# Weight units of a three-branch decoder kernel rounded and subtracted as one instruction instead of two

## The chip, the cores and the metric
The kernel runs on one core of one Trainium2 chip. The metric is the device time of one execution in microseconds (us), the median of three runs. The engines are TensorE (PE for its matmuls, PEld for its weight loads), VectorE (DVE), ScalarE (ACT), GpSimd (POOL) and SyncE (SP, here a queue of DMAs). L12 is line 12 of the kernel.

## The reference
Two layers on 256 tokens of width 1024, all in float32. Each layer is a feed-forward block, a mixer and a second feed-forward block:

```
x = x + 0.5 * swiglu(rms_norm(x, ffn1_norm), gate, up, down)     # D_FF = 2816
h = rms_norm(x, mix_norm)
a_q, a_ckv, ..., c_gate, merge_gate = split(h @ w_in)            # 5852 columns
y_a = sparse attention (index scores, top 64 keys of a query)
y_b = causal pooling over windows of 2, 4, 8, 16
y_c = compressed + selected + sliding-window attention, gated
merged = sum over a, b, c of sigmoid(g) * (y @ proj)
x = x + merged @ w_out
x = x + 0.5 * swiglu(rms_norm(x, ffn2_norm), gate, up, down)
```

After the last layer comes a final rms_norm. The work is dominated by the large weights: gate, up, down, w_in, the three projections and w_out.

## The kernel before
**Products in three terms.** TensorE multiplies in the format fp32r, which keeps fewer bits than float32. So each float32 operand is written as a rounded part (hi) and the rest (lo), and `mm3` (L1453 to L1455) makes one product out of three matmuls: hi x hi, hi x lo, lo x hi.

**Units.** The weights come from DRAM as a stream of 198 units of 128 x 2048 float32 (1 MB), 99 per layer: 33 for the first feed-forward block, 33 for the mixer, 33 for the second. A unit passes through a ring of three slots:
1. SyncE loads it into `raw[s]` when the rounding and the subtraction of the unit three before have been counted (`load_next`).
2. ScalarE rounds `raw` into `whi` (`split`, `split_in_loop`, instructions at L580), once the unit is there and TensorE has finished with the unit that had the slot before (`unit_used`).
3. VectorE computes `wlo = raw - whi` (L961), once `hi_done` says that the rounding is finished.
4. TensorE waits for `lo_done` before the first matmul of each half of the unit, and runs 24 matmuls of 512 columns on it: four blocks of weights, three terms each, for two tiles of 128 tokens.

Steps 2 and 3 are done in two parts of 1024 columns (`PARTS = 2`), each with its own instruction and count, so VectorE can subtract the first half while ScalarE rounds the second, and TensorE can use the first half while VectorE subtracts the second. `part_value` turns a unit and a part into the count to wait for.

**Order.** Every engine runs its own list of instructions in a fixed order written out by hand; an engine that waits holds up all that is behind it in its list.

**Feed-forward blocks.** 11 steps of 256 hidden columns, most of them in a loop over i. Per step: two units of gate and up weights into the banks G0 and G1 (token tile 0, then 1; the second unit is first needed 12 matmuls after the first), and one unit of down weights into the four banks of `ACC`. VectorE and ScalarE make the SwiGLU of one step (L1062, L1063), VectorE turns it (16 transposes, L1074), and both split it, while TensorE works on the next step. At the end of a block TensorE turns the last h itself (L1551, in the very last block L1587, one token tile at a time), x is updated (L1101), x is transposed for the next stage (`lift`, L1469), and the next norm is computed.

**Mixer.** Unit 0 and 22 units in pairs (`chunk`) give z and the merge gates; pair c is units 2c-1 and 2c. Between the chunks stand the index scores, top-k rounds, and from chunk 6 on eleven batches of attention: scores on TensorE (`batch_scores`), mask and maximum on VectorE (`mask_and_max`, L1210), exponentials on ScalarE (`exps`, L766), weighting and turning on VectorE (`weigh`, L1225 to L1238), values on TensorE. The units 12 to 24 are rounded and subtracted between those steps. Units 23 to 28 are the projections, with the gating of the branches on VectorE, and units 29 to 32 are w_out, with the update of x at L1387. The two parts of units 25 to 29 are subtracted apart, with gating between them.

**The opening of layer 0** treats units 0 to 2 by hand, in quarters and halves.

Of the kernel before, what the change touches and what calls it, by code (L numbers as in the profile page):

```python
# [24 lines left out]
F32 = mybir.dt.float32  # L25
F32R = mybir.dt.float32r
I32 = mybir.dt.int32
ALU = mybir.AluOpType
ACT = mybir.ActivationFunctionType
# [20 lines left out]
RING = 3  # L50
CREDIT = RING
PARTS = 2
# [5 lines left out]
LAYER_UNITS = 2 * FFN_UNITS + MIX_UNITS  # L58
# [67 lines left out]
def trunk(nc, x_in, pos_in, stream, small_in, w1_in, const_in, final_in, out):  # L126
    ctx = ExitStack()
    with ctx:
        def sb(name, shape, dt=F32):
            return ctx.enter_context(nc.sbuf_tensor(name, shape, dt))  # L130

        def sem(name):
            return ctx.enter_context(nc.semaphore(name))
# [3 lines left out]
        raw = [sb(f"raw{i}", [P, UNIT]) for i in range(RING)]  # L137
        whi = [sb(f"whi{i}", [P, UNIT], F32R) for i in range(RING)]
        wlo = [sb(f"wlo{i}", [P, UNIT], F32R) for i in range(RING)]
# [87 lines left out]
        hi_done = sem("hi_done")  # L227
        lo_done = sem("lo_done")
# [117 lines left out]
        def part_value(n, part, base=0):  # L346

            return base * PARTS + (n * PARTS + part + 1 + CREDIT * PARTS)
# [228 lines left out]
        def _(act):  # L577
            def round_part(s, part):
                c = slice(part * PART, (part + 1) * PART)
                act.activation(whi[s][:, c], raw[s][:, c], ACT.Copy).then_inc(hi_done, 1)  # L580

            def round_unit(s):
                for part in range(PARTS):
                    round_part(s, part)

            def split(l, at, u):
                n = at + u
                s = n % RING

                act.wait_ge(raw_in[s], (l * (LAYER_UNITS // RING) + n // RING + 1) * 16)  # L590

                act.wait_ge(unit_used, l * LAYER_UNITS + (n + 1))
                round_unit(s)

            def split_in_loop(l, i, at, u):

                n = at + u
                s = n % RING
                act.wait_ge(raw_in[s], (l * (LAYER_UNITS // RING) + i + n // RING + 1) * 16)
                act.wait_ge(unit_used, l * LAYER_UNITS + i * RING + (n + 1))  # L600
                round_unit(s)

            def lift(l, which, tok, halves=range(2)):
                v = lift_of(l, which)
# [21 lines left out]
            def ffn(l, occ):  # L626
                o = l * 2 + occ
                at = occ * (FFN_UNITS + MIX_UNITS)
                if l == 0 and occ == 0:
                    act.wait_ge(unit_used, 1)  # L630
                    lift(l, 0, 0, [0])
                    act.wait_ge(first_part_in, 16)
                    act.activation(whi[0][:, 0:512], raw[0][:, 0:512], ACT.Copy).then_inc(first_hi_done, 1)
                    act.activation(whi[0][:, 512:PART], raw[0][:, 512:PART], ACT.Copy).then_inc(hi_done, 1)
                    act.wait_ge(raw_in[0], 16)
                    round_part(0, 1)
                    lift(l, 0, 0, [1])
                    split(l, at, 1)
                    lift(l, 0, 1, [0])
                    square(lift_of(l, 0), 1)  # L640
                    lift(l, 0, 1, [1])
                    act.wait_ge(raw_in[2], 16)
                    act.wait_ge(unit_used, 3)
                    round_part(2, 0)
                    act.wait_ge(small_in_sem, 16)
# [27 lines left out]
                else:  # L673
# [5 lines left out]
                    if l == L - 1:  # L679

                        act.wait_ge(x_up, 12 * L)
                        act.dma_start(gain, final_in.partition_broadcast(P)).then_inc(final_in_sem, 16)
                split(l, at, 3)
                swish(o * FI, 1, l * LAYER_UNITS + (at + 1))
                split(l, at, 4)
                round_h(o * FI + 1, 0, by_dve)
                with act.Fori(1, FI - 1) as i:
                    g = o * FI + i
                    swish(g, 0, None)
                    split_in_loop(l, i, at, 2)  # L690
                    swish(g, 1, l * LAYER_UNITS + i * RING + at)
                    split_in_loop(l, i, at, 3)
                    split_in_loop(l, i, at, 4)
                    round_h(g + 1, 0, by_dve)
# [248 lines left out]
        def _(dve):  # L943
            steps = Steps(dve, dve_step)

            def split(l, at, u, *parts):
                n = at + u
                for part in parts or range(PARTS):

                    dve.wait_ge(hi_done, part_value(n, part, l * LAYER_UNITS))  # L950
                    subtract_hi(n % RING, part)

            def split_in_loop(l, i, at, u):
                n = at + u
                for part in range(PARTS):
                    dve.wait_ge(hi_done, part_value(n, part, l * LAYER_UNITS + i * RING))
                    subtract_hi(n % RING, part)

            def subtract_hi(s, part):
                c = slice(part * PART, (part + 1) * PART)  # L960
                dve.tensor_tensor(  # L961
                    wlo[s][:, c], raw[s][:, c], whi[s][:, c].bitcast(F32), ALU.subtract
                ).then_inc(lo_done, 1)
# [1073 lines left out]
```

## Time and profile before

| | |
|---|---|
| median of 3 runs | 1187.15 us (1187.13 to 1187.31) |
| the profiled execution's own time | 1187.4 us |
| its span, first to last instruction | 1185.6 us |
| TensorE matmuls busy | 1175.6 us, 99% of the span |
| TensorE weight loads busy | 967.1 us, 82% |
| VectorE busy | 978.5 us, 83% |
| ScalarE busy | 614.8 us, 52% |
| GpSimd busy | 74.8 us, 6% |
| mean granted clock of TensorE | 0.999 of full speed |
| a unit's load, issue to landing | 4.7 us (median of 200) |

Busy times come from one profiled execution. Matmuls are pipelined, so a busy TensorE is not one at its peak, and its pace is better seen in the starts of its weight loads. In the timeline, neighbouring instructions of one form are merged into one row with their count, and the bracket at the end of a row gives the idle time of the engine before it and what ended it.

### The profile page before, as it was taken

The page shows a single profiled execution, that of the slowest core. Times are in us where ns is not written, and L with a number is a line of the kernel's source. Part 1 is how long each engine was busy: PE and PEld are TensorE (multiplying, and loading weights), DVE is VectorE, ACT ScalarE, POOL GpSimd, SP SyncE. Part 2 cuts the span into 40 slices and gives each one's busy share as a digit, 9 for nine tenths or more (in the row PEclk, how much of TensorE's full clock was granted, in tenths as well). Part 3 has the DMA queues.
Part 4 walks back from the last instruction along what each step waited for, and adds up shares of the span by engine and source line. Part 5 has one row for each costly group of instructions (what it writes and reads, how often), then busy time and mean ns, then how long its engine had stood idle before and what let it go on. Part 6 is the DMA issues. An engine that isn't in the chain of part 4 may idle for free.

```text
span 1185.6 us, 18902 instructions
## 1 busy us (share of the span) xinstructions
PE 1175.6 (99%) x6446; PEld 967.1 (82%) x6446; DVE 978.5 (83%) x2108; ACT 614.8 (52%) x1043; POOL 74.8 (6%) x151
## 2 busy tenths in 40 slices
PE   9999999999999999999999999999999999999997
PEld 7888888887778888888888888888877888888886
DVE  8988887588878698888798898775889696988886
ACT  5544446556654454444464444465566545444443
POOL 5300000420000000000000000024100000000000
PEclk9999999999999999999999999999999999999999
DMA  9654554553445465455565556545543554655553
GB/s 376 233 203 177 185 203 152 189 176 116 148 175 177 178 220 193 180 201 186 204 231 196 208 181 212 185 150 184 166 152 110 201 188 158 229 191 198 212 177 142
DMA packets 37143, 223.53 MB, mean 189 GB/s; under 512 B 6752, under 2 KB 9440, under 8 KB 11232
## 3 DMA queue, kind: packets, MB, share of 16 engines
q1 hardware_dynamic: 35360, 216.36, 51.4%
q10 hardware_dynamic: 1696, 6.43, 1.6%
q8 instruction: 35, 0.57, 0.2%
q14 instruction: 20, 0.16, 0.0%
q0 software_dynamic: 32, 0.00, 0.0%
HBM read 218.58 MB, written 1.05 MB: 185 GB/s over the span
## 4 chain that ended last, share of the span: by engine, by line
PE 87%; DVE 8%; ACT 2%; issue 2%; DVEq 0%; ACTq 0%
PE G L1453 21%; PE G L1455 21%; PE G L1454 21%; PE SC L1453 3%; PE SC L1455 3%; PE SC L1454 3%; PE TO L1453 3%; PE TO L1455 3%; PE TO L1454 3%; DVE wlo L961 3%; ACT probs L766 2%; DVE sm L1210 1%; DVE probs L1237 1%; PE TO L1469 1%; PE TO L1743 1%
## 5 line engine op out<-in xcount | busy, mean ns | idle before, releaser
L961 DVE TENSOR_TENSOR wlo<-raw,whi 128x1024 fp32r<-128x1024 f32 x393 | 466.6, 1227 | 113.8 <-ACT whi L580 111.7
L580 ACT ACTIVATE whi<-raw 128x1024 fp32r<-128x1024 f32 x395 | 396.1, 1053 | 266.2 <-PE G L1455 148.4
L1453 PE MATMUL G<-whi,xhi 128*128 128x512 f32 x1184 | 463.8, 392 | 1.5 <-DVE wlo L1029 0.7
L1455 PE MATMUL G<-whi,xlo 128*128 128x512 f32 x1184 | 457.5, 386 | 0.0
L1454 PE MATMUL G<-wlo,xhi 128*128 128x512 f32 x1184 | 457.4, 386 | 0.0
L1453 PEld LDWEIGHTS G<-whi,xhi 128*128 128x128 f32 x1184 | 222.4, 188 | 55.7 <-issue 7.3
L1455 PEld LDWEIGHTS G<-whi,xlo 128*128 128x128 f32 x1184 | 222.4, 188 | 45.8
L1454 PEld LDWEIGHTS G<-wlo,xhi 128*128 128x128 f32 x1184 | 222.6, 188 | 42.8
L1074 DVE STREAM_TRANSPOSE shared_q<-shared_q 32x128 f32<-32x128 f32 x640 | 193.4, 302 | 8.3
L652 ACT ACTIVATE shared_q<-G,stat 128x256 f32<-128x256 f32 x88 | 41.8, 475 | 77.8 <-PE G L1455 74.0
L1453 PE MATMUL TO<-whi,ybhi 128*128 128x512 f32 x176 | 69.0, 392 | 0.0
L1453 PE MATMUL SC<-whi,ybhi 128*128 128x512 f32 x176 | 68.7, 390 | 0.0
L1455 PE MATMUL TO<-whi,yblo 128*128 128x512 f32 x176 | 68.6, 390 | 0.0
L1455 PE MATMUL SC<-whi,yblo 128*128 128x512 f32 x176 | 68.5, 389 | 0.0
L1454 PE MATMUL TO<-wlo,ybhi 128*128 128x512 f32 x176 | 68.5, 389 | 0.0
L1454 PE MATMUL SC<-wlo,ybhi 128*128 128x512 f32 x176 | 68.5, 389 | 0.0
L766 ACT ACTIVATE probs<-sm,stat 128x128 f32<-128x128 f32 (+1 forms) x96 | 42.5, 444 | 45.9 <-DVE stat L1216 45.9
L658 ACT ACTIVATE ybhi<-shared_q 128x512 fp32r<-128x512 f32 x40 | 25.3, 633 | 76.8 <-DVE shared_q L1074 76.8
L484 POOL TENSOR_TENSOR rot<-z,trig 128x64 f32<-128x64 f32 (+3 forms) x14 | 9.5, 677 | 758.7 <-ACT z L723 758.4
L1063 DVE SCALAR_TENSOR_TENSOR shared_q<-shared_q,stat,G 128x256 f32<-128x256 f32 x88 | 42.4, 481 | 3.1
L1455 PEld LDWEIGHTS SC<-whi,yblo 128*128 128x128 f32 x176 | 33.0, 188 | 7.0
L1455 PEld LDWEIGHTS TO<-whi,yblo 128*128 128x128 f32 x176 | 33.0, 188 | 6.9
(209 smaller groups left out, 969.9 us busy)
## 6 DMA issues: line engine op xcount, KB each, us to landing
raw<-stream SPq DMA_DIRECT2D x200, 1024.0 KB, 4.7
gates<-w_in ACTq DMA_DIRECT2D x2, 2048.0 KB, 9.4
z<-z SPq DMA_DIRECT2D x32, 64.0 KB, 4.4
x<-x_in SPq DMA_DIRECT2D x4, 256.0 KB, 5.9
raw<-stream SPq DMA_DIRECT2D x2, 512.0 KB, 5.6
small<-small_in ACTq DMA_DIRECT2D x2, 414.5 KB, 3.3
const<-const_in SPq DMA_DIRECT2D x1, 690.0 KB, 11.9
z<-zkv SPq DMA_DIRECT2D x32, 16.0 KB, 1.8
```

Source lines behind the costliest of these rows:

```text
L580: act.activation(whi[s][:, c], raw[s][:, c], ACT.Copy).then_inc(hi_done, 1)
L652: act.activation(tg[:, tok, :], G[tok][:, 0:FCH], ACT.Tanh, scale=rs_half[:, tok : tok + 1]).then_inc(tanh_done, 1)
L658: act.activation(hThi[j].rearrange("p k t -> p (k t)"), turned, ACT.Copy).then_inc(ht_hi_done, 1)
L766: ins = act.activation(p[:, hh * w : hh * w + n], sm[:, hh * w : hh * w + n], ACT.Exp, scale=0.125, bias=negmax[:, hh : hh + 1], accum_out ...
L961: dve.tensor_tensor(wlo[s][:, c], raw[s][:, c], whi[s][:, c].bitcast(F32), ALU.subtract).then_inc(lo_done, 1)
L1063: dve.scalar_tensor_tensor(h[:, tok, :], h[:, tok, :], rs_sq[:, tok : tok + 1], G[tok][:, FCH : 2 * FCH], ALU.mult, ALU.mult).then_inc(h_d ...
L1074: ins = dve.transpose(turned[32 * c : 32 * c + 32, :, :, r, :], blocks[32 * r : 32 * r + 32, :, :, c, :])
L1210: ins = dve.tensor_tensor_reduce(sm[:, hh * w : hh * w + n], SC[hh % 2][:, (hh // 2) * n : (hh // 2 + 1) * n], bias, 1.0, -3.4e38, ALU.add ...
L1237: then(dve.tensor_tensor(p, p, f.unsqueeze(2).to_broadcast([P, nh, n]), ALU.mult))
L1453: pe.matmul(o, ahi, bhi, start=first, stop=False)
L1454: pe.matmul(o, ahi, blo, start=False, stop=False)
L1455: return pe.matmul(o, alo, bhi, start=False, stop=last)
```

## The change
The rounding of a unit on ScalarE and its subtraction on VectorE become one instruction of 2048 columns each, which adds 2 to its semaphore when it is done, in `split` and `split_in_loop`. The subtraction waits for the whole rounding. Where a caller names the parts (unit 1's second part in the opening, `split(l, at, 4, 0)` and `(..., 1)`, the first unit behind a feed-forward block, the mixer's units 25 to 29), VectorE still subtracts in two parts, but the wait in front of each is for the whole rounding. The hand-written opening of units 0 to 2 calls `round_part` and `subtract_hi` itself and stays; of it only unit 1's rounding, made by `split`, becomes whole. TensorE's and SyncE's waits are not edited.

```diff
 # ScalarE, split(); in split_in_loop() the same
                 act.wait_ge(unit_used, l * LAYER_UNITS + (n + 1))
-                round_unit(s)
+                act.activation(whi[s][:, :], raw[s][:, :], ACT.Copy).then_inc(hi_done, PARTS)
 # VectorE
             def split(l, at, u, *parts):
                 n = at + u
-                for part in parts or range(PARTS):
-
-                    dve.wait_ge(hi_done, part_value(n, part, l * LAYER_UNITS))
-                    subtract_hi(n % RING, part)
+                s = n % RING
+                dve.wait_ge(hi_done, part_value(n, PARTS - 1, l * LAYER_UNITS))
+                if not parts:
+                    dve.tensor_tensor(
+                        wlo[s][:, :], raw[s][:, :], whi[s][:, :].bitcast(F32), ALU.subtract).then_inc(lo_done, PARTS)
+                for part in parts:
+                    subtract_hi(s, part)
 
             def split_in_loop(l, i, at, u):
                 n = at + u
-                for part in range(PARTS):
-                    dve.wait_ge(hi_done, part_value(n, part, l * LAYER_UNITS + i * RING))
-                    subtract_hi(n % RING, part)
+                s = n % RING
+                dve.wait_ge(hi_done, part_value(n, PARTS - 1, l * LAYER_UNITS + i * RING))
+                dve.tensor_tensor(
+                    wlo[s][:, :], raw[s][:, :], whi[s][:, :].bitcast(F32), ALU.subtract).then_inc(lo_done, PARTS)
```

## Rows read from the trace of the kernel before

**Rows 1.** Busy time (count) of each engine by window, granted clock, DMA share, GB/s
```profile
100.00:150.00 50.00, 50.00 (x223) 41.38 (x222) 42.95 (x83) 22.66 (x28) 0.00 (x0) 1.00 0.53 192
260.00:280.00 20.00, 20.00 (x120) 16.33 (x120) 17.61 (x68) 15.14 (x56) 4.01 (x4) 1.00 0.31 107
```

**Rows 2.** Groups by line and form: busy us, mean ns, idle before, releasers
```profile
L961 DVE TENSOR_TENSOR wlo<-raw,whi 128x1024 fp32r<-128x1024 f32 x393 | 466.6, 1227 | 113.8 <-ACT whi L580 111.7
...
L580 ACT ACTIVATE whi<-raw 128x1024 fp32r<-128x1024 f32 x395 | 396.1, 1053 | 266.2 <-PE G L1455 148.4 <-PE TO L1455 116.5 <-DMA raw<-stream 1.2
...
L1080 DVE TENSOR_TENSOR yblo<-shared_q,ybhi 128x512 fp32r<-128x512 f32 x40 | 27.4, 684 | 0.0
...
L658 ACT ACTIVATE ybhi<-shared_q 128x512 fp32r<-128x512 f32 x40 | 25.3, 633 | 76.8 <-DVE shared_q L1074 76.8
```

**Rows 3.** Timeline of a feed-forward loop iteration: start, us, engine, line
```profile
63.52 2.36 DVE L961 TENSOR_TENSOR wlo<-raw,whi 128x1024 fp32r<-128x1024 f32 x2 [1.51 <-ACT whi L580]
...
66.65 1.22 DVE L961 TENSOR_TENSOR wlo<-raw,whi 128x1024 fp32r<-128x1024 f32 x1
...
70.17 0.19 PEld L1453 LDWEIGHTS G<-whi,xhi 128*128 128x128 f32 x1
```

**Rows 4.** Timeline, mixer of layer 0, first half of unit 3
```profile
207.49 1.23 DVE L961 TENSOR_TENSOR wlo<-raw,whi 128x1024 fp32r<-128x1024 f32 x1
...
208.85 0.19 PEld L1453 LDWEIGHTS G<-whi,xhi 128*128 128x128 f32 x1
```

**Rows 5.** Timeline, mixer of layer 0, units 12 and 14
```profile
262.41 1.99 ACT L580 ACTIVATE whi<-raw 128x1024 fp32r<-128x1024 f32 x2
...
263.56 2.36 DVE L961 TENSOR_TENSOR wlo<-raw,whi 128x1024 fp32r<-128x1024 f32 x2 [1.54 <-ACT whi L580]
265.83 0.20 DVE L1225 RECIPROCAL fac<-stat 128x8 f32<-128x8 f32 x1
...
280.42 1.99 ACT L580 ACTIVATE whi<-raw 128x1024 fp32r<-128x1024 f32 x2
...
281.82 1.18 DVE L961 TENSOR_TENSOR wlo<-raw,whi 128x1024 fp32r<-128x1024 f32 x1
...
283.55 0.19 PEld L1453 LDWEIGHTS G<-whi,xhi 128*128 128x128 f32 x1
```

**Rows 6.** Timeline, mixer of layer 0, units 18, 20, 22
```profile
313.92 2.35 DVE L961 TENSOR_TENSOR wlo<-raw,whi 128x1024 fp32r<-128x1024 f32 x2
...
315.20 0.19 PEld L1453 LDWEIGHTS G<-whi,xhi 128*128 128x128 f32 x1 [0.68 <-DVE wlo L961]
...
328.33 0.42 DVE L1210 CUSTOM_DVE_ANT_0 sm<-SC,work 128x256 f32<-128x256 f32 x1 [0.25 <-issue]
...
329.91 1.22 DVE L961 TENSOR_TENSOR wlo<-raw,whi 128x1024 fp32r<-128x1024 f32 x1
...
331.18 0.19 PEld L1453 LDWEIGHTS G<-whi,xhi 128*128 128x128 f32 x1 [0.36 <-DVE wlo L961]
...
343.64 0.19 PEld L1453 LDWEIGHTS G<-whi,xhi 128*128 128x128 f32 x1 [0.41 <-DVE wlo L961]
```

**Rows 7.** Timeline, ends of three stages
```profile
177.82 2.36 DVE L961 TENSOR_TENSOR wlo<-raw,whi 128x1024 fp32r<-128x1024 f32 x2 [2.11 <-ACT whi L580]
...
180.55 0.48 DVE L1063 SCALAR_TENSOR_TENSOR shared_q<-shared_q,stat,G 128x256 f32<-128x256 f32 x1
...
181.69 0.14 PEld L1551 LDWEIGHTS TO<-const,shared_q 128*128 128x128 f32 x1
...
414.44 0.69 DVE L1387 SCALAR_TENSOR_TENSOR x<-G,x 128x512 f32<-128x512 f32 x1
...
415.46 0.47 PEld L1469 LDWEIGHTS TO<-const,x 128*128 128x128 f32 x4
...
1168.80 0.48 DVE L1063 SCALAR_TENSOR_TENSOR shared_q<-shared_q,stat,G 128x256 f32<-128x256 f32 x1
...
1169.80 0.14 PEld L1587 LDWEIGHTS TO<-const,shared_q 128*128 128x128 f32 x1
```

More of the change, by code:

```diff
@@ L600, in split_in_loop @@
                 act.wait_ge(unit_used, l * LAYER_UNITS + i * RING + (n + 1))
-                round_unit(s)
+                act.activation(whi[s][:, :], raw[s][:, :], ACT.Copy).then_inc(hi_done, PARTS)
             def lift(l, which, tok, halves=range(2)):
```

## The prediction, made before the changed kernel was run

> **What bounds the kernel now.** I read the page first: TensorE busy 99% of the span, VectorE 83%, ScalarE 52%. The windows view says this holds by stage [rows 1]. In the feed-forward loops 222 weight loads start in 50 us, one each 0.225 us, at a granted clock of 1.00, the higher of the two levels (2.4 GHz), and nothing else is full; in the mixer VectorE has 17.6 of 20 us. So nothing that only lightens ScalarE or VectorE shortens the program, and time is lost wherever TensorE is made to wait for a weight unit. I therefore looked in the timeline for each place where a unit's first half arrives, and compared it with the weight load that waits for it. In the loops the reader is to see slack of microseconds [rows 3], in the mixer none [rows 4, 5, 6].
>
> **What one whole instruction costs.** VectorE's 1024-wide subtraction takes 1.227 us and the 512-wide form 0.684, ScalarE's rounding 1.053 and 0.633 [rows 2]. From that slope a 2048-wide subtraction takes 1.227 + 2 x 0.543 = 2.31 us and a rounding 1.053 + 2 x 0.42 = 1.89. Bounds: with no fixed part at all, four times the slope, 2.17 and 1.68; with no saving at all, twice the half, 2.45 and 2.11. I take the slope. Two parts now overlap a little: the pair spans 2.35 to 2.36 and frees the engine after about 2.27 (263.56 to 265.83, [rows 5]); the whole frees it after 2.22. So VectorE gains 0.05 us a unit and ScalarE some 0.1. Of the 393 and 395 instructions [rows 2] 37 and 3 keep their size (the opening, split(..., 4) and the units whose parts are named), so (393 - 37) / 2 = 178 units are subtracted whole and (395 - 3) / 2 = 196 rounded whole. All of that saving lies beside TensorE and is worth nothing where TensorE does not wait.
>
> What is lost is larger. (a) Where VectorE is late and ScalarE is not, PE's first half comes after 2.31 instead of 1.22: 1.09 later. (b) Where VectorE waits for ScalarE, it starts after the whole rounding: 1.89 - 1.05 = 0.84 later by the durations, of which 0.78 to 0.86 remains after the gaps, and everything queued behind it on VectorE slips by 0.73 to 0.8. Waits of TensorE for part 0 or 1 now fall together. Each whole instruction adds 2 to its semaphore where each half added 1; no row has a compute instruction that adds 2. If it costs anything, I bound it by the overlap of 0.09 us of two neighbours (2 x 1.227 less 2.36), which a separate step behind the instruction would take away: 0 to 0.1, and I take 0.
>
> The Trainium skill (VectorE: DVE Perf Modes, section on the TRN2 errata) says that operations from SBUF pay a fixed cost per instruction, which a single large tile pays once. The trace agrees in direction, 1.227 being less than twice 0.684 [rows 2]. That page's formula for fp32 tensor_tensor gives 2.29 us for 2048, by which the sum below would be 0.2 us smaller. It is a rule for the change; its own rival is below.
>
> **Feed-forward loops, 0.** The subtraction of the next first unit starts at 63.52 behind ScalarE, and the load that uses it is at 70.17, the start of the next iteration [rows 3]. Now it ends at 65.88; whole it would end at 63.52 + 0.86 + 2.31 = 66.7, 3.5 us ahead. The second unit follows at 66.65, needed 12 matmuls after 70.17, at 72.9; even 0.8 late it ends at 69.8. VectorE's idle 1.51 us before 63.52 swallows the slip each iteration, so it does not add up. If that cover were gone, each iteration would pay it (rival 3).
>
> **Mixer, unit 3.** VectorE comes late, out of the key norm's square root chain: part 0 at 207.49 for 1.23, done 208.72; TensorE loads it at 208.85 [rows 4]. No slack. ScalarE is not the cause: it rounds this unit from 204.82 and would be done at 206.7. The whole is done at 207.49 + 2.31 = 209.80 and the load, 0.13 behind as now, at 209.93: +1.08.
>
> **Mixer, units 12 and 14.** At 263.56 VectorE has waited 1.54 us for ScalarE, which began at 262.41 [rows 5]. Now it would begin at 262.41 + 1.89 + 0.04 = 264.34, and the work behind (L1225, at 265.83) slips 0.73. That work is a chain: weigh, mask and maximum, ScalarE's exponentials, and behind these on ScalarE the rounding of unit 14. So that begins at 280.42 + 0.73 = 281.15 and ends at 283.04; VectorE starts at 283.08 instead of 281.82, is done at 285.39, and the load at 283.55 goes at 285.44: +1.89. A first load after a stall is followed closely by the second, which gives back 0.1: +1.79.
>
> **Mixer, units 18, 20, 22.** TensorE already waits for the first half, 0.68, 0.36 and 0.41 us [rows 6]. For 18, VectorE is by then 1.26 - 4 x 0.05 = about 1.1 late (its chain, against TensorE's 1.89): it starts at 315.0, is done at 317.3, load at 317.4 instead of 315.20, 2.17 late, +0.28 on top of 1.89. Between 18 and 20 VectorE waits for TensorE's scores, 0.25 us at 328.33 [rows 6], so it takes up TensorE's delay in full and then case (a) comes on top: 329.91 + 2.31 against + 1.22, +1.09. Unit 22 is the same, less one saving: +1.07. Counted at nothing: unit 16, which I work out to arrive just in time; units 25 to 29, whose subtractions stay halved with gate work between them, so that the TensorE work of a whole unit (24 matmuls, 5.4 us) covers the later rounding.
>
> Per layer 1.08 + 1.79 + 0.28 + 1.09 + 1.07 = 5.3, two layers 10.6.
>
> **Stage ends.** End of a feed-forward stage: VectorE's pair there waits for ScalarE (2.11 us idle before 177.82); whole it starts at 178.67 and frees at 180.89, so L1063, at 180.55 for 0.48 (0.45 behind L1062), ends at 181.82 and TensorE's transposes, which need it, go at 181.86, not 181.69 [rows 7]. With the x update behind the next unit I take 0.22, three times: 0.66. End of the mixer: the unit in front of the last x update waits for ScalarE in the same way, so the update moves by 0.7, from 414.44 to about 415.1, is done 0.69 later at 415.8, and the second four transposes, which begin 0.1 behind 415.46, need it, so they go at about 415.86: 0.3, twice: 0.6. Last stage: the same pair delays the small subtraction and L1063 from 1168.80 to 1169.5; TensorE needs it at 1169.80, now at 1170.1: 0.33 [rows 7]. The opening of the first stage, where VectorE has no slack either, I put at 0.2, the size of the smallest of these; 0 to 0.5. The rest of split(4) keeps its parts and only waits for the whole rounding, long done. Sum of the ends 1.8.
>
> **DMA.** A unit's next load, on SyncE's queue, waits for its rounding and its subtraction, which end up to 0.9 later. In the loops the slot's next rounding is one iteration, 72 matmuls or 16.3 us, behind the last one; the subtraction ends some 4.5 us into that, and the table's 4.7 us from issue to landing leave 7. 0.
>
> **Sum.** 10.6 + 1.8 = 12.4 us. The profiled execution took 1187.4 us (span 1185.6), so 1199.8; the median of the runs is 0.25 below, so 1199.5 us, 1.0% slower.
>
> **Rivals.**
> 1. Faster. Place: VectorE's chain of the mixer, 260 to 345 us. If every instruction saved there counts and the handoffs cost nothing, the most that can come back is what TensorE waits there now [rows 6], less the 0.04 that any load shows: 0.64 + 0.32 + 0.37 = 1.33 a layer, 2.7 us, so 1184.5. It decides from the point where the whole subtraction is done before TensorE comes for its first column, that is, within the 1.2 us of a half plus these waits, 1.9 at most. Against it: four slopes of 512 alone is 2.17. Chance 0.02. (What the Trainium skill's page named above promises, a fixed cost paid once, would work through this rival.)
> 2. Nothing: all slips fall into VectorE's and ScalarE's idle time, as TensorE's 99% suggests; 1187.2. Against it stand the three loads that wait at this moment [rows 6] and unit 3 with 0.13 us. Chance 0.03.
> 3. Cascade into the loops. If more than one unit per iteration waits for ScalarE, 3 x 0.86 exceeds VectorE's idle time (1.5 of 16.3 us) by about 1.0; 36 iterations give +36 us, about 1235. Against it: the second and third subtractions now start with ScalarE done. Chance 0.05.
> 4. Only the edges pay: the chain from 12 to 14 is cut (VectorE catches up), and units 3, 20 and 22 alone cost 1.09 each, 6.5 us, perhaps with the ends: 1193.7 to 1195.5. For it: exps wait for several things. Chance 0.13.
>
> Forecast: 0.77. The bounds of the whole subtraction (0.14 each way, at five places a layer) and rounding (0.2, at two) make 2.2 us each way (5 x 0.14 + 2 x 0.2 = 1.1 a layer); with rival 4, taken in whole, below and some growth above, the range is 1193.5 to 1204. A measurement here tells 0.2% (2.4 us) from no change. Faster 0.02 (rival 1), same 0.03 (rival 2), slower 0.95 (the rest).
>
> **What would show it.** In the changed profile: subtractions of 2048 at 2.31 us and roundings at 1.89; no wait for wlo in the loops; in each mixer new waits of a weight load for wlo near 210, 285, 318, 335 and 349 us, 1.1 to 1.9 us long; both layers alike; clock unchanged. It is wrong if a 2048-wide form leaves the slope, if unit 14 does not wait, or if the loops show any wait.

## The result, and the profile after

The changed kernel takes 1201.19 us (median of 4 runs, 1200.85 to 1201.59), the kernel before 1187.23 us beside it (1187.13 to 1187.46): a ratio of 1.0118, with a 95% interval of 1.0107 to 1.0130. That is 1.2% slower, +13.96 us, where 12.4 us were forecast. The profiled execution took 1201.59 us with a span of 1199.8 us.

The page of the changed kernel: busy time and count by engine, the granted clock in tenths by slice, the chain that ended last, and three groups (busy us, mean ns, idle before them and its releaser).

```profile
PE 1179.2 (98%) x6446; PEld 966.4 (81%) x6446; DVE 966.7 (81%) x1930; ACT 596.5 (50%) x847; POOL 82.5 (7%) x151
...
PEclk9999999999999999999999999999999999999999
...
PE 79%; DVE 11%; ACT 5%; issue 4%; DMA 1%; SPq 0%; DVEq 0%; ACTq 0%
...
L960 DVE TENSOR_TENSOR wlo<-raw,whi 128x2048 fp32r<-128x2048 f32 x108 | 247.3, 2290 | 67.9 <-ACT whi L601 66.8
L601 ACT ACTIVATE whi<-raw 128x2048 fp32r<-128x2048 f32 x108 | 206.7, 1914 | 187.0 <-PE TO L1459 115.7
...
L951 DVE TENSOR_TENSOR wlo<-raw,whi 128x2048 fp32r<-128x2048 f32 x70 | 160.7, 2303 | 66.6 <-ACT whi L593 65.7
```

VectorE and ScalarE did get lighter, by 12 and 18 us, and 178 and 196 whole instructions are there (108 + 70; 108 in the loops, 88 outside). They last 2290 to 2303 and 1914 ns, against the 2.31 and 1.89 us that the slope of [rows 2] gave. And yet the program is longer: in the list of waits (what a weight load waited for: us in total, times, longest) the subtraction stands for

```profile
PEld G L1457 <- DVE wlo L951: 12.3, 9, 2.1
```

The lines of VectorE and TensorE lie 4 further down in this kernel: L1457 is L1453 of before. To see where the time went, I lay the 6446 weight loads of both traces side by side in their order and look at how much later each one starts. This lateness grows only at a few places and is flat between them (within 0.1 us). The windows of [rows 1], the same stretches now (busy us and count by engine, clock, DMA share, GB/s):

```profile
100.00:150.00 50.00, 50.00 (x222) 41.44 (x221) 42.31 (x75) 22.71 (x19) 0.00 (x0) 1.00 0.53 189
260.00:280.00 20.00, 20.00 (x118) 16.57 (x119) 16.73 (x64) 13.32 (x45) 4.92 (x4) 1.00 0.40 140
```

In the loops TensorE keeps its pace, 222 matmuls in 50 us at a granted clock of 1.00, with VectorE (x75 for x83) and ScalarE (x19 for x28) doing fewer instructions. The mixer of layer 0, in the order of time; each row of TensorE for a unit answers to the one with the same unit in [rows 4], [rows 5] or [rows 6], the rows at 422.92 and 1184.16 to [rows 7], and that at 608.75 to a load that stands at 600.75 in the kernel before:

```profile
209.02 4.76 DVE L951 TENSOR_TENSOR wlo<-raw,whi 128x2048 fp32r<-128x2048 f32 x2
...
211.43 0.19 PEld L1457 LDWEIGHTS G<-whi,xhi 128*128 128x128 f32 x1 [1.07 <-ACT z L723]
...
266.98 2.29 DVE L951 TENSOR_TENSOR wlo<-raw,whi 128x2048 fp32r<-128x2048 f32 x1 [2.42 <-ACT whi L593]
...
283.77 1.90 ACT L593 ACTIVATE whi<-raw 128x2048 fp32r<-128x2048 f32 x1
285.78 2.29 DVE L951 TENSOR_TENSOR wlo<-raw,whi 128x2048 fp32r<-128x2048 f32 x1 [0.52 <-ACT whi L593]
288.13 0.19 PEld L1457 LDWEIGHTS G<-whi,xhi 128*128 128x128 f32 x1 [2.08 <-DVE wlo L951]
...
320.09 0.19 PEld L1457 LDWEIGHTS G<-whi,xhi 128*128 128x128 f32 x1 [1.07 <-DVE wlo L951]
...
337.18 0.19 PEld L1457 LDWEIGHTS G<-whi,xhi 128*128 128x128 f32 x1 [1.43 <-DVE wlo L951]
...
350.64 0.19 PEld L1457 LDWEIGHTS G<-whi,xhi 128*128 128x128 f32 x1 [1.42 <-DVE wlo L951]
...
422.92 0.20 PEld L1473 LDWEIGHTS TO<-const,x 128*128 128x128 f32 x2 [0.36 <-DVE x L1391]
...
605.39 2.29 DVE L951 TENSOR_TENSOR wlo<-raw,whi 128x2048 fp32r<-128x2048 f32 x1 [0.51 <-ACT whi L593]
...
608.35 0.34 DVE L989 SCALAR_TENSOR_TENSOR xlo<-TO,small,xhi 128x128 fp32r<-128x128 f32 x1
...
608.75 0.19 PEld L1457 LDWEIGHTS G<-whi,xhi 128*128 128x128 f32 x1 [0.54 <-DVE xlo L989]
...
1184.16 0.20 PEld L1591 LDWEIGHTS TO<-const,shared_q 128*128 128x128 f32 x2 [0.43 <-issue]
```

Two readings. The wait of unit 3 is put down to ScalarE's z, but the first of VectorE's two subtractions of 2.29 us from 209.02 ends at 211.31, and the load goes 0.12 behind it: the named releaser is not the late one. And the two waits of units 20 and 22 are 1.43 and 1.42, of which 0.36 and 0.41 stood there before [rows 6]; what counts is the difference.

Each step in the table is the lateness of the flat stretch behind a place less that of the flat stretch before it. It can be up to 0.2 less than what the first load behind the place loses, as the loads behind it follow more closely.

| place | step, layer 0 | step, layer 1 | forecast |
|---|---|---|---|
| opening of the first stage | 1.23 | | 0.2 |
| unit 3 | 1.07 | 1.13 | 1.08 |
| units 12 and 14 | 1.96 | 1.95 | 1.79 |
| unit 18 | 0.43 | 0.43 | 0.28 |
| unit 20 | 1.06 | 1.04 | 1.09 |
| unit 22 | 1.04 | 1.01 | 1.07 |
| projections of the mixer | -0.06 | -0.09 | 0 |
| end of the first feed-forward | 0.24 | 0.27 | 0.22 |
| end of the mixer | 0.34 | 0.32 | 0.3 |
| end of the second feed-forward | 0.59 | 0.21 | 0.22, 0.33 |
| feed-forward loops | 0 | 0 | 0 |

Together 14.2 us in the profiled executions. Where the units around them are as in the changed kernel, the other profiled executions repeat the steps of the mixer and of the ends to 0.1 us, but for the end of layer 0's second feed-forward (0.59 to 0.91); the opening scatters more. In the middle of the first loop, at 100 us, the executions of the six kernels with the whole rounding of unit 1 (this one and those of experiments 2, 5, 6, 8 and 9) are 0.68 to 1.52 us late, mean 1.18, and those of the seven others, with it in halves, -0.57 to 0.77, mean 0.09. So the opening costs 1.1 us on the average, with 0.5 to 0.7 us of scatter in one execution.

### The profile page after: what moved, and what is told of

It is laid out like the page before. It is cut to its first block, busy times and chain, and to the rows that moved or that the text cites. A ratio compares the mean times of both kernels' runs of the same rounds, so it can differ in the third digit from the quotient of the medians.

```text
span 1199.8 us, 18658 instructions
## 1 busy us (share of the span) xinstructions
PE 1179.2 (98%) x6446; PEld 966.4 (81%) x6446; DVE 966.7 (81%) x1930; ACT 596.5 (50%) x847; POOL 82.5 (7%) x151
## 4 chain that ended last, share of the span: by engine, by line
PE 79%; DVE 11%; ACT 5%; issue 4%; DMA 1%; SPq 0%; DVEq 0%; ACTq 0%
PE G L1457 19%; PE G L1459 19%; PE G L1458 19%; DVE wlo L951 4%; PE SC L1457 3%; PE SC L1459 3%; PE SC L1458 3%; PE TO L1457 3%; PE TO L1459 3%; PE TO L1458 3%; ACT probs L766 2%; DVE sm L1214 2%; ACT whi L593 2%; DVE probs L1241 2%; PE TO L1686 1%
## 5 line engine op out<-in xcount | busy, mean ns | idle before, releaser
L1457 PE MATMUL G<-whi,xhi 128*128 128x512 f32 x1184 | 464.0, 392 | 11.6 <-DVE wlo L951 10.4
L960 DVE TENSOR_TENSOR wlo<-raw,whi 128x2048 fp32r<-128x2048 f32 x108 | 247.3, 2290 | 67.9 <-ACT whi L601 66.8
L601 ACT ACTIVATE whi<-raw 128x2048 fp32r<-128x2048 f32 x108 | 206.7, 1914 | 187.0 <-PE TO L1459 115.7
L1457 PEld LDWEIGHTS G<-whi,xhi 128*128 128x128 f32 x1184 | 222.4, 188 | 67.1 <-DVE wlo L951 12.3
L951 DVE TENSOR_TENSOR wlo<-raw,whi 128x2048 fp32r<-128x2048 f32 x70 | 160.7, 2303 | 66.6 <-ACT whi L593 65.7
L593 ACT ACTIVATE whi<-raw 128x2048 fp32r<-128x2048 f32 x88 | 168.3, 1915 | 85.1 <-PE G L1459 77.6
L1457 PE MATMUL TO<-whi,ybhi 128*128 128x512 f32 x176 | 69.1, 392 | 0.0
L1457 PE MATMUL SC<-whi,ybhi 128*128 128x512 f32 x176 | 68.7, 391 | 0.0
L484 POOL TENSOR_TENSOR rot<-z,trig 128x64 f32<-128x64 f32 (+3 forms) x14 | 12.7, 904 | 762.4 <-ACT z L723 762.1
L965 DVE TENSOR_TENSOR wlo<-raw,whi 128x1024 fp32r<-128x1024 f32 x37 | 45.2, 1221 | 10.5 <-ACT whi L593 9.9
```

The lines of the kernel that those rows point to most:

```text
L593: act.activation(whi[s][:, :], raw[s][:, :], ACT.Copy).then_inc(hi_done, PARTS)
L601: act.activation(whi[s][:, :], raw[s][:, :], ACT.Copy).then_inc(hi_done, PARTS)
L951: dve.tensor_tensor(wlo[s][:, :], raw[s][:, :], whi[s][:, :].bitcast(F32), ALU.subtract).then_inc(lo_done, PARTS)
L960: dve.tensor_tensor(wlo[s][:, :], raw[s][:, :], whi[s][:, :].bitcast(F32), ALU.subtract).then_inc(lo_done, PARTS)
L965: dve.tensor_tensor(wlo[s][:, c], raw[s][:, c], whi[s][:, c].bitcast(F32), ALU.subtract).then_inc(lo_done, 1)
L1457: pe.matmul(o, ahi, bhi, start=first, stop=False)
```

## The experiments

In each, both rounding and subtraction of a unit are meant where nothing else is said. The time is compared with that of the kernel before, run beside it. "Lateness" is again that of the weight loads against the trace of the kernel before. The kernels that put some units back into two parts differ from the changed kernel only by a condition, which has the place of `IN_PARTS`:

```diff
 # ScalarE, split()
-                act.activation(whi[s][:, :], raw[s][:, :], ACT.Copy).then_inc(hi_done, PARTS)
+                if IN_PARTS(n):
+                    round_unit(s)
+                else:
+                    act.activation(whi[s][:, :], raw[s][:, :], ACT.Copy).then_inc(hi_done, PARTS)
 # VectorE, split()
+                if IN_PARTS(n):
+                    for part in parts or range(PARTS):
+                        dve.wait_ge(hi_done, part_value(n, part, l * LAYER_UNITS))
+                        subtract_hi(s, part)
+                    return
```

### 1. Only the loops whole
The kernel before, with the new `split_in_loop` on both engines and the old `split`.

> The kernel before, with rounding and subtraction whole only in the feed-forward loops (108 of the 198 units), everything else in two parts. Theory: 0, since the units arrive 3.5 us ahead of TensorE: 1187.2 us, and no wait for wlo in the loops. Rival 3 of the prediction, a cascade: up to 1235 us; rival, a small price in each iteration (increments of 2, handoffs), 36 x 0.05 = 1.8 us: 1189.0 us.

Measured: 1187.11 us against 1187.54, ratio 0.9998 (0.9989 to 1.0007). 108 of the 198 units whole, and nothing happens, neither loss nor gain; no weight load waits anywhere in 40 to 165 us, in this kernel or in the two others. The cascade (rival 3) is out, and so is a price of each iteration. VectorE's busy time fell here as well and bought nothing, as TensorE does not wait there.

### 2. Only the rounding whole
ScalarE as changed, VectorE as before (its wait for the first part is now met by the end of the whole rounding).

```diff
 # VectorE, split(), against the changed kernel
-                dve.wait_ge(hi_done, part_value(n, PARTS - 1, l * LAYER_UNITS))
-                if not parts:
-                    dve.tensor_tensor(
-                        wlo[s][:, :], raw[s][:, :], whi[s][:, :].bitcast(F32), ALU.subtract).then_inc(lo_done, PARTS)
-                for part in parts:
-                    subtract_hi(s, part)
+                for part in parts or range(PARTS):
+                    dve.wait_ge(hi_done, part_value(n, part, l * LAYER_UNITS))
+                    subtract_hi(n % RING, part)
```

> Only ScalarE's rounding is whole; VectorE still subtracts in halves, but can begin only after the whole rounding. Theory of the prediction: two separate causes. Where VectorE is late of itself (units 3, 20, 22), nothing is lost; where it waits for ScalarE, about 0.8 is lost and the work behind it slips. Unit 14's first half would then come 0.73 late through the exponentials and again 0.84 late through its own whole rounding, but is needed only when the half is done, so its load goes some 0.8 to 0.9 late; unit 18 adds 0.1 to 0.4. With the opening (1.0, if unit 1's whole rounding is what delayed it) and the stage ends (1.8 to 2.0): 1187.2 + 2 x (0.85 + 0.25) + 1.0 + 1.9 = 1192.3 us. Rival, the length of the subtraction is what costs everywhere: then only the opening is left, 1188.3 us. Rival, the wait for ScalarE alone carries the whole loss: 1201 us.

Measured: 1193.80 us, +6.26, ratio 1.0053 (1.0040 to 1.0067). Both rivals are far off. Units 3, 20 and 22 show no step; the loss sits in the opening, at unit 14 (1.1 a layer), behind it, at unit 18 (0.2) and at the ends. It is 1.5 us more than I expected. One reason is that unit 14's rounding slips further than in the changed kernel:

```profile
283.26 1.90 ACT L593 ACTIVATE whi<-raw 128x2048 fp32r<-128x2048 f32 x1
...
285.20 2.36 DVE L961 TENSOR_TENSOR wlo<-raw,whi 128x1024 fp32r<-128x1024 f32 x2 [0.45 <-ACT whi L593]
...
286.48 0.19 PEld L1453 LDWEIGHTS G<-whi,xhi 128*128 128x128 f32 x1 [1.24 <-DVE wlo L961]
```

TensorE is 1.73 late when it comes here, so the rounding, which began at 280.42 [rows 5], would begin at 282.15 if it were as late; it begins at 283.26, 1.11 later still. In the changed kernel TensorE is 2.54 late, having lost 1.07 at unit 3, and the rounding begins at 283.77, only 0.81 late by that measure. A loss at one place is in part a head start for the chain behind it.

The second reason is a place where no weight unit is waited for. At 305.44 TensorE's attention values (L1743, at 302.19 before) wait for a subtraction of VectorE (`yclo`, L1243), which has moved from 301.21 to 304.64; that costs 0.37 us in each mixer. In the changed kernel it costs nothing, as TensorE is later there than VectorE's chain. The rest is the opening, 1.52 us late in this execution.

### 3. Only the subtraction whole
ScalarE as before, in two instructions; VectorE as changed.

> Only VectorE's subtraction is whole, behind both halves of ScalarE's rounding, which stay two instructions of 1053 ns. Theory: nearly all of the loss is here, since a whole subtraction must wait for the last rounding and TensorE for the whole subtraction: 1201.2 less the opening (1.0, where unit 1 is subtracted in quarters and halves and its first half is again rounded early), plus 0.1 later at each of the waits for ScalarE (1.99 for the pair against 1.91 for the whole, some 6 places): 1200.2 to 1200.8 us. Rival, whole rounding is an own cause that adds to it: about 1196.

Measured: 1203.83 us, +16.3, ratio 1.0141 (1.0125 to 1.0156): slower than the change itself, by more than I expected. Three parts of it can be seen. The pair of roundings ends later than the whole one (1.99 against 1.90 us), and VectorE now waits for its end everywhere: the first load of unit 14 loses 2.22 in both layers instead of 2.05 and 2.04. The ends of stages grow by 0.1 each, that of layer 0's second feed-forward by 0.3. And in layer 1 TensorE's clock fell behind unit 14's stall. The windows of before, at and after it, and the same in layer 0:

```profile
875.00:880.00 5.00, 3.27 (x16) 2.17 (x12) 4.29 (x8) 5.00 (x11) 0.00 (x0) 1.00 0.00 2
881.50:884.00 2.50, 2.50 (x8) 1.71 (x6) 2.47 (x4) 2.08 (x8) 0.00 (x0) 0.50 0.84 331
885.00:888.00 3.00, 3.00 (x97) 2.45 (x84) 1.73 (x4) 0.13 (x1) 0.00 (x0) 1.00 0.16 32
...
282.50:287.50 5.00, 3.37 (x16) 2.20 (x14) 4.29 (x6) 5.00 (x11) 0.00 (x0) 1.00 0.00 0
288.00:292.00 4.00, 4.00 (x84) 3.24 (x84) 3.90 (x11) 2.65 (x9) 0.00 (x0) 1.00 0.76 268
```

The granted clock is 0.50 (1.2 GHz) from 881.5 to 884.0 and full again by 885. TensorE's lateness grows by 1.5 us over this stretch, of which unit 18's smaller step (0.15 for 0.43) gives 0.3 back. It is not one odd execution: the mean granted clock of all four runs of this kernel is 0.996 or 0.997, against 0.998 or 0.999 in every run of the other edited kernels, and the two runs at 0.996 are the longest (1204.23 and 1204.84 us, against 1203.12 and 1203.44). That the clock fell twice in those two is likely but was not profiled. Together with experiment 2: whole rounding with halved subtraction costs 6.3 us, halved rounding with whole subtraction 16.3, of which about 1.2 are the clock, both whole 14.0. The costs do not add, since a whole subtraction waits for the last of the rounding anyway; then one rounding is better than two.

### 4. The opening in parts
`IN_PARTS` is unit 1 of the first stage.

> The changed kernel, with unit 1 of the very first stage alone rounded in two parts again. Theory: the step of 1.07 us at the second unit of the opening comes from that one whole rounding, so 1201.2 - 1.0 = 1200.2 us, and what the trace shows as 1.2 us of shift by 35 us becomes 0.2. Rival, the opening's shift is scatter of the first transfers: it stays, 1201.2 us.

Measured: 1200.80 us, +13.3 against its own runs of before where the change has +14.0, ratio 1.0114 (1.0098 to 1.0129). In the medians 0.7 comes back, where 1.0 was expected, and the intervals of the two ratios overlap, so the medians alone do not show it. In the profiled executions 1.07 comes back: the lateness at 100 us is 0.16 instead of 1.23, and 13.2 at the end instead of 14.2. The means over the executions given above say 1.1. The changed kernel, and below it this one:

```profile
11.03 1.92 ACT L593 ACTIVATE whi<-raw 128x2048 fp32r<-128x2048 f32 x1 [0.73 <-issue]
...
12.98 0.69 DVE L1049 TENSOR_TENSOR wlo<-raw,whi 128x512 fp32r<-128x512 f32 x1 [1.34 <-ACT whi L593]
...
13.79 0.19 PEld L1457 LDWEIGHTS G<-whi,xhi 128*128 128x128 f32 x1 [0.71 <-issue]
```

```profile
10.69 2.01 ACT L580 ACTIVATE whi<-raw 128x1024 fp32r<-128x1024 f32 x2 [0.36 <-DMA raw<-stream]
...
11.79 0.69 DVE L1057 TENSOR_TENSOR wlo<-raw,whi 128x512 fp32r<-128x512 f32 x1
...
12.60 0.19 PEld L1465 LDWEIGHTS G<-whi,xhi 128*128 128x128 f32 x1 [0.16 <-issue]
```

VectorE's first quarter of 512 columns begins 1.95 us behind the start of the whole rounding and 1.10 behind that of the first half: 0.85 from the merge. The other 0.34 of the 1.19 between the two loads is that the rounding itself began later, at 11.03 for 10.69 (10.82 in the kernel before), which is part of the scatter. The opening was cut into quarters, and one whole instruction in front of them undoes it.

### 5 and 6. Unit 12 alone, unit 14 alone, in parts

> The changed kernel, with unit 12 of each mixer alone in two parts on both engines. Theory of the prediction (a chain from unit 12 through weigh, maximum and exponentials to unit 14's rounding carries 0.73 of unit 14's 1.89): the step at unit 14 falls from 1.9 to 1.2, and as VectorE is then less far behind, unit 18's step may grow by part of it: 1201.2 - 2 x 0.7 = 1199.8 us, up to 1200.6 if unit 18 takes some back. Rival 4, the chain is cut anyway (exponentials wait for several things): unchanged, 1201.2 us.

> The changed kernel, with unit 14 of each mixer alone in two parts on both engines. Theory: its load goes only 0.73 - 0.6 = 0.1 to 0.3 late instead of 1.9, but VectorE stays 1.1 late behind it, and the next units (16 or 18) come late against a TensorE that has lost less: the gain of 1.7 is given back at units 16 and 18 except for VectorE's own savings, so that the sum up to unit 18 falls from 2.3 to 1.5 to 2.2 a layer: 1199.6 to 1201.2 us. Rival, each place pays by itself: 1201.2 - 2 x 1.7 = 1197.8 us.

Measured: 1200.03 us (+12.7, ratio 1.0107, 1.0091 to 1.0122) and 1200.13 us (+12.8, ratio 1.0109, 1.0094 to 1.0125). With unit 12 in parts, unit 14's step falls from 1.96 and 1.95 to 1.11 and 1.12, and unit 18 stays at 0.44: the chain from 12 to 14 exists and carries 0.84, and rival 4 is out. With unit 14 in parts its first load loses 0.34 (the first row below), but then the next first unit waits:

```profile
286.23 0.19 PEld L1465 LDWEIGHTS G<-whi,xhi 128*128 128x128 f32 x1 [0.38 <-DVE wlo L973]
...
300.54 2.25 DVE L959 TENSOR_TENSOR wlo<-raw,whi 128x2048 fp32r<-128x2048 f32 x1
...
302.84 0.19 PEld L1465 LDWEIGHTS G<-whi,xhi 128*128 128x128 f32 x1 [1.13 <-DVE wlo L959]
```

This is unit 16, with no wait in either kernel so far. Of 1.7 us saved at 14, 1.0 are given back at 16 and 0.1 at 18: a stall hides the next one of the same kind.

### 7. Six units of each mixer in parts, and unit 1
`IN_PARTS` is unit 1 and the mixer's units 3, 12, 14, 18, 20 and 22.

> The changed kernel, with six units of each mixer (3, 12, 14, 18, 20, 22) and unit 1 of the opening in two parts; the other mixer units, the loops and the stage ends stay whole. Theory: these six carry all of the mixer's 5.6 us a layer; left are the stage ends, 2.0 us, and up to 0.5 a layer where unit 16 or 24 takes over: 1187.2 + 2.0 = 1189.2 us, at most 1190.2. Rival, the loss moves to the neighbours that are still whole (16, 24, 10, 13): above 1192 us.

Measured: 1190.72 us, +3.4, ratio 1.0031 (1.0019 to 1.0043). 10.6 of 14 us come back, 0.5 less than the theory allowed at least, as one neighbour was left out of it. Unit 4 has taken over from unit 3:

```profile
207.98 2.37 DVE L973 TENSOR_TENSOR wlo<-raw,whi 128x1024 fp32r<-128x1024 f32 x2
210.26 4.88 DVE L959 TENSOR_TENSOR wlo<-raw,whi 128x2048 fp32r<-128x2048 f32 x2
...
212.87 0.19 PEld L1465 LDWEIGHTS G<-whi,xhi 128*128 128x128 f32 x1 [0.93 <-DVE wlo L959]
```

Three subtractions stand in a row on a VectorE that is late, and TensorE follows at their heels; the step is 0.79 and 0.82 us. Unit 16 takes 0.45, and unit 18 gives 0.55 back.

### 8 and 9. The whole mixer in parts; the stage ends in parts
In the first, `IN_PARTS` is the mixer's units 3 to 29. In the second it is the units around the stage ends: the last two of each layer's first feed-forward block, the mixer's first three, and all those outside the loop from the mixer's unit 30 to the end of the layer.

> The changed kernel, with all mixer units from 3 to 29 in two parts; the loops, the opening and the stage ends stay whole. Theory: 1201.2 less 2 x 5.6 us = 1190.0 us; what is left is 1.2 of the opening and about 1.7 of the ends. Rival: if the mixer's steps are partly a consequence of the delays at its start, less comes back.

> The changed kernel, with the units around the stage ends in two parts (31 to 35 of each layer's first block and the mixer's first three, and everything from the mixer's unit 30 to the end of the layer outside the loop). Mixer 3 to 29, loops and opening stay whole. Theory: the ends' own steps add up to 14.2 - 1.2 (opening) - 11.2 (mixer) = 1.8 us, which comes back: 1201.2 - 1.8 = 1199.4 us. Rival: the ends are late because what comes before them is late; then little comes back and it stays above 1200.5.

Measured: 1190.56 us, +3.2, ratio 1.0028 (1.0017 to 1.0038), and 1199.57 us, +12.1, ratio 1.0103 (1.0087 to 1.0118). The first is 0.6 above what was expected, the second 0.2: the mixer holds 10.7, the ends 1.9 us. In the first trace the end of layer 0's second feed-forward costs 0.91 instead of 0.59. The trace of the first shows no step at all between 193 and 415 us; that of the second shows those of the mixer unchanged and none at a stage's end.

### 10 and 11. A finer cut than before
The kernel before, with the first half of some units subtracted in two quarters. Semaphores count quarters (each half adds 2, everywhere).

```diff
 # VectorE, split()
-                    subtract_hi(n % RING, part)
+                    if part == 0 and not parts and n - FFN_UNITS in QUARTERED:
+                        for q in range(2):
+                            c = slice(q * 512, (q + 1) * 512)
+                            dve.tensor_tensor(
+                                wlo[n % RING][:, c], raw[n % RING][:, c], whi[n % RING][:, c].bitcast(F32), ALU.subtract
+                            ).then_inc(lo_done, 1)
+                    else:
+                        subtract_hi(n % RING, part)
 # TensorE, unit_gemm(): waits for quarter 0, before its fourth weight load for quarter 1,
 # before its seventh for the second half
```

> The kernel before with the cut made finer where TensorE waits: of units 18, 20 and 22 of each mixer the first half is subtracted as two instructions of 512 columns, and TensorE waits for the first quarter, then the second, then the second half. Semaphores count quarters, so each half everywhere adds 2. Theory (TensorE waits for the end of the instruction that carries its first column): the first weights come 1.227 - 0.684 = 0.54 us earlier, of the waits of 0.68, 0.36 and 0.41 us the parts above 0.04 go: 0.54 + 0.32 + 0.37 = 1.2 a layer, so 1187.3 - 2.5 = 1184.9 us. It is also the test of an increment of 2: if each cost 0.05 to 0.1, the mixer's chains would slip and the gain shrink. Rival, VectorE's own chain sets the pace there and one more instruction per unit (0.05 to 0.14) takes it back: 1187 us or above.

> As the one with quarters at 18, 20, 22, with quarters also at units 3, 4, 10, 12, 13, 14, 16, 17 and 24. Theory: no TensorE wait stands there in the kernel before, so nothing more is gained; the further instructions lengthen VectorE's chain by 0.05 to 0.1 each, of which unit 14 and 18 pass on some: 1185 to 1186.5 us. Rival: TensorE, now earlier, would wait at more of them, and the finer cut pays again: under 1184.5.

Measured: 1186.92 us against 1187.48, ratio 0.9996 (0.9987 to 1.0005), and 1187.60 us, ratio 1.0001 (0.9992 to 1.0010). The 2.5 us are not there. Unit 18 in the first of the two:

```profile
313.96 1.29 DVE L958 TENSOR_TENSOR wlo<-raw,whi 128x512 fp32r<-128x512 f32 x2
...
314.70 0.19 PEld L1464 LDWEIGHTS G<-whi,xhi 128*128 128x128 f32 x1 [0.31 <-DVE wlo L958]
315.17 1.22 DVE L972 TENSOR_TENSOR wlo<-raw,whi 128x1024 fp32r<-128x1024 f32 x1
316.44 0.19 PEld L1464 LDWEIGHTS G<-whi,xhi 128*128 128x128 f32 x1 [0.52 <-DVE wlo L972]
```

The first load goes 0.50 us earlier than at 315.20 [rows 6]; 0.13 of that this execution has from its opening, and 0.37 are gained here. But for token tile 0 TensorE has used up the half after six weight loads, 1.3 us, and the second half comes no earlier than it did: a wait of 0.52 stands one half further on, and that load goes at 316.44, where the kernel before has it at 316.47. What was gained is lost again. This is the rival's reason: VectorE's own chain sets the pace, and it ends the second half at 316.39. Some 0.15 us remain at units 20 and 22, 0.6 in the trace in all, too little to tell from no change by the times. With twelve units quartered the attention values of layer 0 wait again for `yclo` on VectorE, as in experiment 2 (0.65 us at 302), and even that is gone.

### 12. Whole only where it is free
`IN_PARTS` is unit 1, the mixer's units 3, 4, 12, 14, 16, 18, 20 and 22, and the stage ends.

> The changed kernel, whole where the runs so far found it free: the loops and the mixer's other units stay whole; in two parts are unit 1 of the opening, the mixer's units 3, 4, 12, 14, 16, 18, 20 and 22, and the units of the stage ends. Theory: unit 4 took over 0.92 us a layer from unit 3 when only six units were in parts, and 16 took 0.55 that 18 gave back; with these two and the ends in parts nothing is left but the opening's 0.2: 1187.3 + 0.2 = 1187.5 us. Rival, another neighbour (2, 5, 13, 24) takes over in its turn: above 1188.5. Rival, the 0.05 us saved at each unit that is whole adds up on VectorE's chain: below 1186.8.

Measured: 1188.28 us against 1187.16, +1.1, ratio 1.0009 (1.0000 to 1.0018). 12.8 of the 14 us are back; what stays above my 0.2 is a step of 0.4 us in each mixer at a place that is not a weight unit at all, TensorE's turning of `ikd` behind GpSimd's rotation. VectorE and GpSimd there:

```profile
208.22 5.03 DVE L973 TENSOR_TENSOR wlo<-raw,whi 128x1024 fp32r<-128x1024 f32 x4
...
210.87 1.30 POOL L485 TENSOR_TENSOR rot<-z,trig 128x64 f32<-128x64 f32 x1
...
213.17 2.40 DVE L959 TENSOR_TENSOR wlo<-raw,whi 128x2048 fp32r<-128x2048 f32 x1
213.51 2.38 POOL L487 TENSOR_TENSOR z<-rot 128x128 f32<-128x128 f32 x1
...
215.94 0.20 PEld L1694 LDWEIGHTS TO<-const,ikd 128*128 128x128 f32 x2 [0.37 <-POOL z L487]
```

The step comes from unit 5, whose subtraction is the whole one at 213.17; with all mixer units in parts (experiment 8) it is not there. The first rival is half right: unit 5 is one of the neighbours it named, but TensorE does not wait for its weights, and 1188.28 lies below its 1188.5. The second is out: VectorE's savings did not add up. The opening is 0.77 late in this execution, with unit 1 in parts, the most of all such kernels. More on GpSimd below.

## Why the prediction came out as it did

**Right: direction, place and mechanism.** TensorE does wait for an instruction's end, and the pairs of roundings and subtractions were what let it start early. The five places in each mixer are those that were named; three of the five terms are within 0.1 us in both layers. Units 12 and 14 cost 0.17 more than the 1.79, as unit 14's rounding is 0.81 behind TensorE's own lateness and not 0.73, and VectorE starts 0.11 behind it and not 0.04; unit 18 is 0.15 above its 0.28. The sum of the mixer is 11.0 us for 10.6. The two causes that the prediction kept apart are shown apart by experiment 2 (units 3, 20 and 22 cost nothing as long as the subtraction is in halves), and the chain from 12 to 14 by experiment 5.

**Right: the loops at 0** (experiment 1), and with it the cover named for them, VectorE's idle time: in front of the loop's first subtraction it was 1.51 us and grew to 2.24, VectorE waiting longer there for the whole rounding without TensorE noticing. DMA at 0 fits too, since no unit's load shows up in a wait of TensorE. An increment of 2 shows no cost: see below.

**Right: the sum of the ends,** 1.6 us without the opening, 2.0 in the trace, 1.9 by experiment 9. One of them is another than the one worked out. At 608.75 it is not the transposes that are late but the small part of the transposed x, queued on VectorE behind the square root of the norm, which is queued behind a whole subtraction; it makes the end of the second feed-forward of layer 0 0.59 instead of 0.22, while the last stage costs 0.21 and not 0.33: its first load loses 0.40, and the second gives 0.17 of it back. The rows of the kernel before that answer to those at 605.39 to 608.75:

```profile
597.29 2.35 DVE L961 TENSOR_TENSOR wlo<-raw,whi 128x1024 fp32r<-128x1024 f32 x2
...
600.30 0.34 DVE L985 SCALAR_TENSOR_TENSOR xlo<-TO,small,xhi 128x128 fp32r<-128x128 f32 x1
...
600.75 0.19 PEld L1453 LDWEIGHTS G<-whi,xhi 128*128 128x128 f32 x1
```

**Mis-sized: the opening,** forecast at 0.2 with a bound of 0.5, found at 1.23, and at 1.1 on the average of the executions. It is the largest miss, 1.0 of the 1.8 us by which the sum was short in the trace. I had written that only unit 1's rounding becomes whole, and then priced the opening like the smallest stage end instead of following the quarters: VectorE's wait for half a rounding became one for a whole, 0.85 us, at a place with no slack. Experiment 4 gives it back in the trace, 1.07 us.

**Too simple: that the terms add.** The places are coupled. Unit 14 put right makes unit 16 wait (experiment 6), unit 3 put right makes unit 4 wait (7), and TensorE's delay at unit 3 takes 0.3 off what the chain behind it costs (2). The forecast had this for unit 18, and for unit 16 as arriving just in time. It says nothing of unit 4, of the attention values at 302 us or of GpSimd's rotation, each of which costs 0.4 to 0.8 us a layer in one of the experiments. That they cost nothing in the change as made, where an earlier stall hides them, was not worked out: this part of the good sum is luck.

**The rivals.** Faster and nothing are excluded by the result, the cascade by experiment 1, the edges alone by experiment 5. The saving at VectorE and ScalarE is real, 12 and 18 us of busy time, and worth nothing: in experiment 1 it lies beside TensorE, and in the mixer the later release costs more. The Trainium skill (VectorE: DVE Perf Modes, section on the TRN2 errata) has a formula for an fp32 tensor_tensor that gives, as an estimate, 2.29 us for 2048 columns, and the trace agrees, with 2290 to 2303 ns. That section also says that a single large tile pays the fixed cost once and many small tiles pay it each. The trace agrees for the engine's own time, with the 12 us saved on VectorE, and the program is 14 us longer all the same.

**Open.** Why the clock fell in layer 1 of experiment 3 and not in layer 0 of it was not tried, nor what makes the opening scatter. Nor was it tried whether a quarter at the end of a unit, instead of at its start, would bring the second half forward.

## What to carry to other kernels

Cutting an operation into parts is not only a question of the fixed cost of an instruction; a consumer sees only the end of an instruction, so a merge costs up to the length of what it no longer gets early wherever the consumer has no slack (1.0 to 1.1 us at units 3, 20 and 22). Where the consumer has slack it shortened the producer by less than 0.1 us and the program by nothing. Look up each place's slack in the timeline before merging, and expect a neighbour to take over when one of several tight places is relieved. A finer cut at the start paid nothing at unit 18, where the last part came no earlier.

## What the runs showed of the hardware

**GpSimd waits out VectorE's instructions.** In experiment 12 the instruction at L485 takes 1.30 us beside VectorE's halves, as in the kernel before, and the one at L487 2.38, beside the whole subtraction that ends at 215.57 (itself 2.40 us long instead of 2.29). In the changed kernel VectorE makes three whole subtractions from 209.02, the last one ending at 216.11:

```profile
209.02 7.09 DVE L951 TENSOR_TENSOR wlo<-raw,whi 128x2048 fp32r<-128x2048 f32 x3
...
211.59 2.37 POOL L485 TENSOR_TENSOR rot<-z,trig 128x64 f32<-128x64 f32 x1
213.92 2.37 POOL L486 TENSOR_TENSOR rot<-z,trig 128x64 f32<-128x64 f32 x1
216.36 0.46 POOL L487 TENSOR_TENSOR z<-rot 128x128 f32<-128x128 f32 x1
```

The same L485 takes 2.37 here, 1.07 more, as much as the subtraction has grown (2.29 against 1.22), and L487, 2.38 there, takes 0.46 once VectorE is done. GpSimd's busy time rose from 74.8 to 82.5 us with the same 151 instructions. GpSimd's durations in a profile are rough, but the starts of L485, L486 and L487 say the same, 2.33 and 2.44 us apart. So the length of VectorE's instructions sets how long GpSimd's last beside them. The Trainium skill (Trainium Architecture — The Big Picture, section What this means for kernel authors) says that VectorE and GpSimd contend for a shared port by an exclusive lock and not by a split of bandwidth. By that rule a GpSimd instruction beside a VectorE one would end only behind it, and the trace agrees: L486 ends at 216.29, 0.18 behind the last subtraction, and L487 of experiment 12 at 215.89, 0.32 behind.

**Increments.** A compute instruction that adds 2 to its semaphore shows no cost. In experiment 10 all halves add 2, and the 1024-wide subtraction has a mean of 1227 ns (x387) as before [rows 2], with pairs of 2.35 to 2.36 us in the loops.

**The clock.** It stayed at 1.00 through stalls of TensorE of 2.08 us in the changed kernel and of 2.25 us in layer 0 of experiment 3, and fell to 0.50, from 881.5 to between 884 and 885 us, behind the stall of 2.25 us in layer 1 of the same execution. The cost was about 1.2 us (1.5 less the 0.3 of unit 18), as much as one of the terms above.
